# A hybrid decoder block on eight cores: norm inside attention's loop, joint value and sum products, inversion through DRAM, state space fed by channels

### What is the reference?

```python
h = rmsnorm(x, norm_mix_g)
proj = h @ w_in                       # q, k, v (12 heads of 64), u (512), gate (2 * 1024)
# attention: three groups of 4 heads, (window, dilation) = (128,1), (512,4), (2048,16);
# rope on the first 16 of 64; per group a banded causal softmax over blocks of 128 keys
# and the block before; groups merged by softmax of their log-sums, which equals
# sum over groups of (p @ v), divided by the sum over groups of l
attn = sum(alpha * o for each group)
# state space: 32 groups of 16 channels, 64 complex states, x_t = a x_{t-1} + B u_t
y = gelu(Re(C x) + d_skip * u);  z = y @ w_glu;  ssm = z[:1024] * sigmoid(z[1024:])
merged = gate0 * (attn @ w_attn_out) + gate1 * ssm
x = x + merged @ w_out
h2 = rmsnorm(x, norm_ffn_g)
x = x + (silu(h2 @ w_ffn_gate) * (h2 @ w_ffn_up)) @ w_ffn_down     # 2816 wide
return rmsnorm(x, norm_final_g)
```

### What was edited?

- Norm is no stage any more. Its 16 tiles are taken up within attention: the squares on ScalarE, (sum + eps) to the power -1/2 on GpSimd, transposes between the blocks' products. Group 0 comes first, in order of time, then group 2, then group 1 by position. The weights of q, k, v and u are all requested when the sequence starts.
- Each head's 128-column value tile holds 64 values and 64 ones, so one product gives values and softmax sums. The rope reads the products' PSUM directly; one exponential serves both banks.
- The sums, one row per head, go to DRAM, come back spread over 128 partitions, are inverted there, and go back and are broadcast to 64 partitions, in four quarters of 512 tokens.
- u is computed channel-major straight after attention, stored, and loaded in 16-partition pieces with the step within the chunk on partitions; y goes back the same way. The scan works on one group of 256 columns at a time, its decay a broadcast scalar, and its cosine and sine products enter TensorE separately (five matrices instead of four). The third table of the setup is gone.
- In the feed-forward the norms' root moves to GpSimd too.

```diff
     out = []
-    for gi, (_, dil) in enumerate(GROUPS):
+    for gi in (0, 2, 1):
+        dil = GROUPS[gi][1]
         nb = (S // dil) // 128
-        for r_ in range(dil):
-            for n_ in range(nb):
-                out.append((gi, dil, r_, n_, r_ * nb + n_))
+        for r_, n_ in sorted(itertools.product(range(dil), range(nb)), key=lambda rn: rn[::-1]):
+            out.append((gi, dil, r_, n_, r_ * nb + n_))
...
                 v.scalar_tensor_tensor(out=tbo[i][:], in0=tb1[:], scalar=-TWO_PI, in1=angb[:],
                                        op0=ALU.mult, op1=ALU.add).then_inc(s, 1)
-            if gb:
-                v.wait_ge(sem("su_tab2"), 16 * gb)
-            v.tensor_tensor(out=v8(tbo[2]), in0=r8b, in1=stb, op=ALU.mult).then_inc(s, 1)
...
+        for gi in (0, 2, 1):
             p.dma_start(out=W3[gi], in_=wqkv[gi].rearrange("(k p) c -> p k c", p=128)).then_inc(sem(f"w_qkv{gi}"), 16)
-        p.wait_ge(sem("b_const"), 2 * (q + 1))
+        p.dma_start(out=WU3, in_=wu.rearrange("(k p) c -> p k c", p=128)).then_inc(sem("w_u"), 16)
...
+        def rstd_of(a_):
+            n = q * NTT + a_
+            p.wait_ge(sem("x_sq"), n + 1)
+            if n >= 4:
+                p.wait_ge(sem("htm"), n - 3)
+            p.tensor_scalar(out=rstd[n % 4][:, 0:1], in0=ss[n % 4][:, 0:1], scalar1=D * 1e-6, scalar2=None,
+                            op0=ALU.add).then_inc(sem("x_ms"), 1)
+            p.wait_ge(sem("x_ms"), n + 1)
+            p.tensor_tensor(out=rstd[n % 4][:, 0:1], in0=rstd[n % 4][:, 0:1], in1=mhalf[:, 0:1],
+                            op=ALU.pow).then_inc(sem("x_rstd"), 1)
...
+            if ix + 6 < NTT:
+                rstd_of(ix + 6)
             p.wait_ge(sem("b_exp"), b + 1)
...
+            nk = 2 if B[3] > 0 else 1
+            p.tensor_tensor(out=PP4[b % 2][:, 0:nk], in0=PP4[b % 2][:, 0:nk],
+                            in1=mk[:].rearrange("p (c q) -> p c q", c=2)[:, 0:nk, :].unsqueeze(2).to_broadcast([128, nk, 4, 128]),
+                            op=ALU.mult).then_inc(sem("b_mask"), 1)
...
+        def hT(a_):
+            n = q * NTT + a_
+            pe.wait_ge(sem("htm"), n + 1)
+            if n:
+                pe.wait_ge(sem("h_fm"), n)
+            for kc in range(8):
+                t = pe.transpose(bfv(7)[:, kc * 128:(kc + 1) * 128], htm[n % 2][:, kc * 128:(kc + 1) * 128], identb[:])
+            t.then_inc(sem("hT"), 1)
...
-                seq = [(vt, cp, h) for (vt, cp) in kbs for h in (2 * j, 2 * j + 1)]
-                for i_, (vt, cp, h) in enumerate(seq):
-                    pe.matmul(banks[5][:, j * 128:(j + 1) * 128], lhsT=vt[:, h * 128:(h + 1) * 128],
-                              rhs=PP4[b % 2][:, cp, h, :], start=i_ == 0, stop=i_ == len(seq) - 1)
-                for i_, (vt, cp, h) in enumerate(seq):
-                    t = pe.matmul(banks[5][:, 256 + j * 128:256 + (j + 1) * 128], lhsT=(onesE, onesO)[h % 2][:],
-                                  rhs=PP4[b % 2][:, cp, h, :], start=i_ == 0, stop=i_ == len(seq) - 1)
+            kbs = ([(vaug[before(B, b) % 9], 1)] if B[3] > 0 else []) + [(vaug[b % 9], 0)]
+            for h in range(4):
+                for i_, (vt, cp) in enumerate(kbs):
+                    t = pe.matmul(banks[6][:, h * 128:(h + 1) * 128], lhsT=vt[:, h * 128:(h + 1) * 128],
+                                  rhs=PP4[b % 2][:, cp, (h % 2) * 2 + h // 2, :], start=i_ == 0, stop=i_ == len(kbs) - 1)
             t.then_inc(sem("b_pv"), 1)
...
+        hT(0)
+        hT(1)
+        proj(0)
+        hT(2)
+        proj(1)
+        hT(3)
+        proj(2)
+        hT(4)
+        transp(0)
         for ix in range(NBLK):
             scores(ix)
             if ix + 1 < NBLK:
@@ -780,89 +743,162 @@
                 pv(ix - 1)
             if ix + 3 < NBLK:
                 proj(ix + 3)
+            if ix + 5 < NTT:
+                hT(ix + 5)
         pv(NBLK - 1)
 
+        pe.wait_ge(sem("w_u"), 16 * (q + 1))
+        pe.wait_ge(sem("b_nope"), b0 + NBLK)
+        for k in range(16):
+            cc, tb = divmod(k, 4)
+            n = q * 16 + k
+            if k >= 2:
+                pe.wait_ge(sem("u_ev"), n - 1)
+            for kc in range(8):
+                t = pe.matmul(banks[k % 2], lhsT=WU3[:, kc, cc * 128:(cc + 1) * 128],
+                              rhs=H3[:, kc, tb * 512:(tb + 1) * 512], start=kc == 0, stop=kc == 7)
+            t.then_inc(sem("u_mm"), 1)
...
+        def square(a_):
+            n = q * NTT + a_
+            a.wait_ge(sem(f"x_in{n % 3}"), 16 * (n // 3 + 1))
+            if n >= 4:
+                a.wait_ge(sem("x_rstd"), n - 3)
+            if n:
+                a.wait_ge(sem("x_sq"), n)
+            a.activation(out=junk[:], in_=xst[n % 3][:], func=AF.Square,
+                         accum_out=ss[n % 4][:, 0:1]).then_inc(sem("x_sq"), 1)
+
+        def hcopy(a_):
+            n = q * NTT + a_
+            a.wait_ge(sem("hT"), n + 1)
+            a.activation(out=H3[:, :, a_ * 128:(a_ + 1) * 128], in_=bfv(7).rearrange("p (k t) -> p k t", k=8),
...
+        def sums(p_):
+            n = q * 4 + p_
+            v.wait_ge(sem("l_in"), 16 * (n + 1))
+            if n >= 2:
+                v.wait_ge(sem("r_out"), 16 * (n - 1))
+            v.reciprocal(out=lrec[n % 2][:], in_=lsum[n % 2][:]).then_inc(sem("l_rec"), 1)
+
+        def divide(p_):
+            n = q * 4 + p_
+            v.wait_ge(sem("r_in"), 64 * (n + 1))
+            for two in range(2):
+                hs = slice(two * 64, (two + 1) * 64)
+                v.tensor_tensor(out=AT3[hs, :, p_ * 512:(p_ + 1) * 512], in0=AC4[hs, two::2, p_ * 512:(p_ + 1) * 512],
+                                in1=REC3[n % 2][hs], op=ALU.mult).then_inc(sem("attn"), 1)
...
+    def sp_attention(sp, q):
+
+        b0 = q * NBLK
+        for p_ in range(4):
+            n = q * 4 + p_
+            sp.wait_ge(sem("b_acc"), b0 + 32 + 4 * (p_ + 1))
+            for two, row in ((0, 64), (1, 0)):
+                for j in range(2):
+                    h = 2 * j + two
+                    sp.dma_start(out=l_dram[n, h:h + 1, :],
+                                 in_=AC4[row:row + 1, h, p_ * 512:(p_ + 1) * 512]).then_inc(sem("l_out"), 16)
+            sp.wait_ge(sem("l_out"), 64 * (n + 1))
+            if n >= 2:
+                sp.wait_ge(sem("l_rec"), n - 1)
+            sp.dma_start(out=lsum[n % 2][:], in_=l_dram[n].rearrange("h (a b) -> (h a) b", b=16)).then_inc(sem("l_in"), 16)
+            sp.wait_ge(sem("l_rec"), n + 1)
+            sp.dma_start(out=r_dram[n].rearrange("h (a b) -> (h a) b", b=16), in_=lrec[n % 2][:]).then_inc(sem("r_out"), 16)
+            sp.wait_ge(sem("r_out"), 16 * (n + 1))
+            if n >= 2:
+                sp.wait_ge(sem("attn"), 2 * (n - 1))
+            for two in range(2):
+                for j in range(2):
+                    h = 2 * j + two
+                    sp.dma_start(out=recb[n % 2][two * 64:(two + 1) * 64, j * 512:(j + 1) * 512],
+                                 in_=r_dram[n, h:h + 1, :].partition_broadcast(64)).then_inc(sem("r_in"), 16)
+        for cc in range(4):
+            sp.wait_ge(sem("u_ev"), q * 16 + cc * 4 + 4)
+            sp.dma_start(out=u_dram[q, cc * 128:(cc + 1) * 128, :], in_=ufm[cc % 2]).then_inc(sem(f"u_st{cc % 2}"), 16)
...
+        def load(cc):
+            n = q * 4 + cc
+            if cc >= 2:
+                sp.wait_ge(sem("y_mm"), q * 32 + (cc - 1) * 8)
+            sp.dma_start(out=mats[cc % 2][:], in_=ssm_mats[cc]).then_inc(sem(f"mats{cc % 2}"), 16)
+            for s_ in range(8):
+                sp.dma_start(out=U3[cc % 2][s_ * 16:(s_ + 1) * 16],
+                             in_=u_dram[q, cc * 128:(cc + 1) * 128, s_ * 256:(s_ + 1) * 256].rearrange(
+                                 "(g c) m -> c g m", g=8)).then_inc(sem(f"U{cc % 2}"), 16)
+
...
+        for cc in range(4):
+            if cc < 3:
+                load_tab(2 * cc + 2)
+                load_tab(2 * cc + 3)
+            sp.wait_ge(sem("y_ev"), q * 32 + cc * 8 + 8)
+            for t_ in range(8):
+                sp.dma_start(out=y_dram[q, cc * 128:(cc + 1) * 128, t_ * 256:(t_ + 1) * 256].rearrange(
+                                 "(g c) m -> c g m", g=8),
+                             in_=ysb[cc % 2][t_ * 16:(t_ + 1) * 16]).then_inc(sem(f"y_st{cc % 2}"), 16)
+            if cc + 2 < 4:
+                load(cc + 2)
+            sp.wait_ge(sem(f"y_st{cc % 2}"), 128 * (q * 2 + cc // 2 + 1))
+            if q * 4 + cc >= 2:
+                sp.wait_ge(sem("yact"), q * 4 + cc - 1)
+            sp.dma_start(out=yfm[cc % 2][:], in_=y_dram[q, cc * 128:(cc + 1) * 128, :]).then_inc(sem(f"y_in{cc % 2}"), 16)
...
+        def in_order(cc):
+            a.wait_ge(sem(f"y_in{cc % 2}"), 16 * (q * 2 + cc // 2 + 1))
+            a.activation(out=YA3[:, cc, :].rearrange("p (m s) -> p m s", s=8),
+                         in_=yfm[cc % 2][:].rearrange("p (s m) -> p m s", s=8), func=AF.Copy).then_inc(sem("yact"), 1)
...
```

(226 more changed lines are left out.)

456 lines of the change are left out of this document (150 added, 306 removed).

### What did one profiled run look like?

How to read it: one execution, slowest core, us unless ns; L and a number is a source line. 1 busy time by engine, 2 the same in 40 slices (tenths; PEclk the granted TensorE clock), 3 DMA queues, 4 the chain that set the end, 5 groups by cost and what they waited for, 6 DMA issues and landing times.

```text
span 2924.6 us, 33679 instructions; the slowest of 8 cores (2889.0 to 2924.6 us)
## 1 busy us (share of the span) xinstructions
PE 2016.1 (69%) x11667; PEld 1059.9 (36%) x11667; DVE 1197.0 (41%) x1807; ACT 809.9 (28%) x1812; POOL 240.8 (8%) x187
## 2 busy tenths in 40 slices
PE   0202898142199964994412599908999999999998
PEld 0101566122044322673311244303444444444443
DVE  6673356456344433468166244401322322223222
ACT  1435444022012234542111121111332322323321
POOL 0000343011000001441011000020000000000000
PEclk9999999575599986997755799958999999999999
DMA  2055300311631125000331612295202112112011
GB/s 55 30 198 136 48 2 2 115 65 65 113 81 58 58 101 123 2 2 1 115 129 24 113 58 81 73 195 105 87 15 72 51 51 73 44 44 87 20 53 44
DMA packets 69204, 203.84 MB, mean 70 GB/s; under 512 B 15280, under 2 KB 23984, under 8 KB 65968
## 3 DMA queue, kind: packets, MB, share of 16 engines
q1 hardware_dynamic: 49632, 155.03, 15.4%
q0 software_dynamic: 19408, 46.66, 9.5%
HBM read 198.00 MB, written 50.33 MB: 85 GB/s over the span
## 4 chain that ended last, share of the span: by engine, by line
PE 61%; DVE 15%; DMA 9%; issue 6%; ACT 5%; POOL 3%; another core or an unknown queue 2%; DVEq 0%; SPq 0%; ACTq 0%; POOLq 0%
PE bank L1194 10%; PE bank L1187 10%; PE bank L1208 10%; PE bank L1055 4%; PE bank L1060 4%; PE bank L727 3%; PE bank L729 3%; PE bank L1089 3%; DMA waos<-wao 3%; PE bank L924 2%; PE bank L1078 2%; PE bank L1073 2%; DMA wus<-wu 2%; DVE acc L886 2%
## 5 line engine op out<-in xcount | busy, mean ns | idle before, releaser
L1187 PE MATMUL bank<-h2fm,wgs 128*128 128x512 bf16 x1408 | 334.3, 380 | 47.9 <-DMA wgs<-wfg 47.9
L1194 PE MATMUL bank<-h2fm,wus 128*128 128x512 bf16 x1408 | 334.2, 380 | 0.9 <-DMA wus<-wfu 0.9
L1304 DVE TENSOR_TENSOR actb<-sg,bank 128x512 bf16<-128x512 f32 x176 | 121.0, 687 | 469.2 <-PE bank L1194 460.9
L1208 PE MATMUL bank<-wds,actb 128*128 128x512 bf16 x1408 | 308.6, 379 | 5.3 <-DVE actb L1304 5.3
L1187 PEld LDWEIGHTS bank<-h2fm,wgs 128*128 128x128 bf16 x1408 | 138.1, 98 | 215.2 <-issue 50.3
L1252 ACT ACTIVATE sg<-bank 128x512 f32<-128x512 f32 x176 | 105.1, 597 | 400.6 <-PE bank L1187 379.4
L1194 PEld LDWEIGHTS bank<-h2fm,wus 128*128 128x128 bf16 x1408 | 138.0, 98 | 168.6 <-issue 3.4
L1208 PEld LDWEIGHTS bank<-wds,actb 128*128 128x128 bf16 x1408 | 136.3, 98 | 166.0 <-issue 6.7
L1055 PE MATMUL bank<-h_fm,wgt 128*128 128x512 bf16 x512 | 125.3, 389 | 79.3 <-DMA wgt<-wgate 79.3
L727 PE MATMUL bank<-wg,h_fm 128*128 128x384 bf16 x768 | 145.6, 334 | 39.0 <-DMA wg<-wqkv 39.0
L1089 PE MATMUL bank<-wos,mrg 128*128 128x512 bf16 x512 | 128.3, 416 | 36.1 <-DVE mrg L1122 27.6
(11 more groups left out here) (222 smaller groups left out, 3105.8 us busy)
## 6 DMA issues: line engine op xcount, KB each, us to landing
tab<-ssm_tab SPq DMA_DIRECT2D x48, 512.0 KB, 4.9
xst<-x SPq DMA_DIRECT2D x32, 512.0 KB, 3.5
xsd<-x SPq DMA_DIRECT2D x32, 512.0 KB, 5.1
x1buf<-x1s SPq DMA_DIRECT2D x32, 512.0 KB, 2.9
xf<-x1buf SPq DMA_DIRECT2D x32, 512.0 KB, 4.6
xr<-x1buf SPq DMA_DIRECT2D x32, 512.0 KB, 3.4
out<-xr SPq DMA_DIRECT2D x32, 512.0 KB, 2.6
ssm_tab<-tbo SPq DMA_DIRECT2D x12, 1024.0 KB, 4.2
```

The costliest lines, as they stand in the source:

```text
L1187: t = pe.matmul(banks[c % 2][:, :], lhsT=WGF[:, kc, cs], rhs=H2[:, kc, :], start=kc == 0, stop=kc == 7)
L1194: t = pe.matmul(banks[2 + c % 2][:, :], lhsT=WUF[:, kc, cs], rhs=H2[:, kc, :], start=kc == 0, stop=kc == 7)
L1208: t = pe.matmul(banks[4 + half][:, :], lhsT=AC3[:, c, i * 128:(i + 1) * 128], rhs=WDF[:, c, half * 512:(half + 1) * 512], start=c == 0, st ...
L1304: v.tensor_tensor(out=AC3[:, c, :], in0=sg[:], in1=banks[2 + c % 2][:, :], op=ALU.mult).then_inc(sem("f_act"), 1)
```

### How long did it take before?

| | |
|---|---|
| median of 3 (lowest, highest) | 2926.08 us (2924.91, 2929.81) |
| profiled execution, its span | 2926.12 us, 2924.6 us |
| cores | 2889.0 to 2924.6 us, granted clock 0.881 to 0.885 |
| busy PE, VectorE (DVE), ScalarE (ACT), GpSimd (POOL) | 69%, 41%, 28%, 8% |
| moved by DMA | 203.84 MB |

### Did it help?

The edit saved 8.8% of the run time.

The changed kernel takes 2667 and 2674 us, 0.912 of the time before (95% interval 0.909 to 0.915): about 260 us less, where 326 us were forecast.

What follows compares the result with a forecast made beforehand. Fenced stages leaving TensorE idle were taken as the cost; -167 us per sequence, -334 us for two, and about -5 us of setup gave 2587 us, plus a little for waits: 2600 us, 8 in 10 between 2525 and 2700 us.

Steps and rivals of the forecast that it cites:

- Norm goes into the first blocks: Before and in attention: 59 + 16 us go into 16 blocks; pipe fill 20 us, longer blocks 14 us; net -41 us per sequence.
- Half of the products behind the softmax go: Attention, values with sums: about 0.35 us of PE per block saved, -16 us over 48 blocks.
- 48 blocks cost what they did: Attention: 216/48 = 4.5 us per block as before; the first 16 blocks put at 5.4 us for norm's work.
- sum of 2587 us: Whole kernel: forecast total after -334 us for two sequences and about -5 us of setup, before added waits among engines.
- The scan takes 2.4 us per group: State-space scan on VectorE: 2.4 us per group of 256, 77 us in all, -23 us.
- Division leaves 3 us: After attention: reciprocal and multiplication (31 us) leave about 3 us, transfers running under the u products, -28 us.
- the u load none: Before the u products: the 29 us load of the u weights is issued early, -29 us.
- y's way back 14 us: Behind the scan: of 48 us of transposes about 14 us stay as store, load and one copy, -34 us.
- The u products, storing and reloading u take 40 us: Between attention and scan: 40 us against 36 us before; storing and reloading costs about 4 us more than the transposes.
- The losing side: u and y transfers: small pieces hold up each of eight chunks some 45 us, time about 2950 us; slower 0.03.

### Why was the prediction right, and what made it too hopeful?

The main cause of the gain is that TensorE's empty stretches between stages went: from setup to the last of the state space the first sequence takes 411 us instead of 535 us, and 100 of these 124 us are time in which TensorE was idle. Two of the stretches were put back singly. With norm as a stage ahead of attention again the kernel took 2756 us instead of 2670 us, +86 us; with the u weights requested only after the division it took 2729 us, +59 us, although TensorE then stood still for 26 us in a sequence and not for the 61 us of the kernel before. The third is read from the traces alone: the way back of y took 48 us as transposes and takes 11 us as store, load and copy, 74 us for two sequences.

Point by point:

- *Norm goes into the first blocks: 75 us go, 20 us to fill the pipe and 14 us in the blocks come back, net -41 us per sequence.* The mechanism was right: putting norm back cost 43 us per sequence. That the net fits is two misses that cancel. The blocks got only 7 us longer by norm (235 us against 228 us without it). Filling the pipe took 27 us: TensorE's first projection waited for the first weights, whose load took 20.2 us beside x, with the DMA engines 91% busy. GpSimd requested them only 6 us into the stage, after filling the value tiles with ones; what the other order would give was not run.
- *Half of the products behind the softmax go, -16 us.* The price holds: doing the remaining products twice made the kernel 33 us slower, 25 us of it in attention of the profiled run, for two sequences.
- *Apart from norm's 14 us, 48 blocks cost what they did, 216 us, less these 16 us.* This is the step that failed: attention was put at 214 us and took 235 us, and even without norm in it 228 us where 200 us were counted. For waits among the engines the forecast of 2600 us added 13 us in all to its sum of 2587 us, without asking what ScalarE's program order makes TensorE wait. The copy of rotated columns for one block stood behind the evacuation (the copy out of PSUM) of the next, which needs a projection that has still to run, and TensorE waited 74.8 us for it over 96 blocks. With only these two steps exchanged attention took 201 us and the kernel 2606 us. That this is within 6 us of the forecast is chance in part: attention came out 13 us under its 214 us and made up for the scan's miss, below.
- *The scan takes 2.4 us per group, 77 us.* Mis-sized: 2.73 us, 88 us for the 32 groups, and 93 us with what follows the last of them. The estimate scaled the instructions and left out the waits between them: each needs the one before, which cost 37.5 us in both sequences. Taking two groups in turn removed those waits but gained only 17 us, because the cosine product then had to wait for GpSimd's sine product.
- *Division leaves 3 us, the u load none, y's way back 14 us.* They left 0, 0 and 11 us. The one reciprocal over 4096 columns had taken 25.8 us; four over 16 columns take 0.25 us each.
- *The u products, storing and reloading u take 40 us.* They took 30 + 16 us. What the scan waited for last was not u but its tables: they were requested behind the loads of u on the same queue, and landed 8.0 us later, 2.4 us after the first product with the reloaded u.
- *The losing side,* 45 us of stall per chunk from the many small transfers, did not come: once the first sequence's scan had begun, VectorE waited for a table only once, 0.3 us.

In the first sequence the misses add to 6.6 + 20.9 + 16 + 5.5 - 3 - 3 = 43 us (fill, attention, scan, u, division, y). In the second they come to 47 us: 409 us, where 529 - 167 = 362 us were forecast. On the bare sum that makes 2587 + 43 + 47 = 2677 us. The sum left merge and feed-forward as they were; the products of the first merge came out 8 us shorter, 259 us against 267 us at a granted clock of 0.97 against 0.94, and what follows the second state space 5 us shorter, 1321 us against 1326 us. The rest, 2664 us, is within 3 us of the 2667 us measured, inside the range of 2525 to 2700 us.

### What carries over to other kernels?

When stages are merged into one loop, write down for each engine the order of its instructions and ask of each what it waits for: an instruction whose input has long been ready, queued behind one that is not, stalls whoever waits for it, though every engine shows idle time. Price a loop by the longest way round it, waits between dependent instructions of one engine included, not by the busiest engine. When such waits are filled with other work, look at what then starts ahead of what: of the 37.5 us of waits that went from the scan taken in pairs, 28 us came back in a product that now had to wait for another engine's. The large gains came from work that no longer waits for the stage before it to end (loads requested early, norm run under the products), and from taking y back by transfers instead of transposes.

### What did the runs show of the hardware?

VectorE's add of two SBUF operands, 0.29 us alone (the same line at 370.88 us), stretched beside GpSimd's mask until that ended; the products before it, with one operand in PSUM, did not. From the changed kernel's first blocks:

```profile
296.16 0.29 DVE L882 TENSOR_TENSOR rm<-bank,ropec 128x128 f32<-128x128 f32 x1 [0.50 <-PE bank L685]
296.24 2.12 POOL L659 TENSOR_TENSOR pp<-pp,mk 128x1024 bf16<-128x1024 bf16 x1
296.37 0.28 DVE L883 TENSOR_TENSOR rn<-bank,ropes 128x128 f32<-128x128 f32 x1
...
296.82 1.69 DVE L889 TENSOR_TENSOR ro<-rm,rn 128x128 f32<-128x128 f32 x1 [0.17 <-DVE rn L883]
```

The mask ends at 298.36 us, the add at 298.51 us. The Trainium skill's page "SBUF — State Buffer", section "Who interferes with whom", says that a VectorE instruction with two SBUF inputs and a GpSimd instruction that reads SBUF exclude each other for the whole instruction, and that one with at most one SBUF input, outside the modes that use two ports, does not contend. This trace agrees: the add ends 0.15 us after the mask, and the products took 0.29 and 0.28 us beside it. What it costs in attention was not measured; ScalarE's copy of the add's result never stood idle for it (0.0 us).

In these traces the one of the two that starts second is stretched. In the scan VectorE's cosine product (`zc`) and GpSimd's sine product (`zn`) both have two SBUF inputs. First the changed kernel, then the loop in pairs (x2 is two instructions):

```profile
541.71 0.43 DVE L1117 TENSOR_TENSOR zc<-zz,tab 128x256 bf16<-128x256 f32 x1 [0.17 <-DVE zz L1112]
541.74 0.98 POOL L997 TENSOR_TENSOR zn<-zz,tab 128x256 bf16<-128x256 f32 x1 [1.75 <-DVE zz L1112]
```

```profile
544.74 1.77 POOL L997 TENSOR_TENSOR zn<-zz,tab 128x256 bf16<-128x256 f32 x2 [2.95 <-DVE zz L1114]
545.04 1.75 DVE L1120 TENSOR_TENSOR zc<-zz,tab 128x256 bf16<-128x256 f32 x2
```

In the changed kernel VectorE starts 0.03 us ahead and takes 0.43 us, GpSimd 0.98 us; in the one group of the first sequence where GpSimd started 0.32 us ahead, it took 0.73 us and VectorE 0.69 us. In pairs the first group's sine product starts while VectorE is still in the second group's scan, so VectorE's products come second and take 0.92 us in the mean. That took most of what the pairs had won.

For norm GpSimd takes 0.24 us for the add and 0.63 us for the power on one column of 128 values (means of 32). At the kernel's end both stand on the chain that ended last, with 0.23 and 0.58 us between the last tile's squares and its scaling.
